# Preparation stage: VectorE sums the DeltaNet squares of the next tile ahead of the rotary part of this one

## What was changed

The sum of the DeltaNet squares of tile t+1 moves, in VectorE's order alone, from behind the rotary part and the split of tile t to ahead of them. No instruction is added or removed, and the other engines' orders stay.

```diff
-                pipeline(dve, turn, scale, finish, sum_dn)
+                def turn_and_sum(u, t, n):
+                    turn(u, t, n)
+                    sum_dn(u, t, n)
+                pipeline(dve, turn_and_sum, scale, finish)
```

## What the kernel has to compute

```python
tables = axial_rope_tables(T)
aq = apply_axial_rope(rms_norm(aq.reshape(B, T, N_Q_HEADS, HEAD_DIM), q_norm_g), tables)
ak = apply_axial_rope(rms_norm(ak.reshape(B, T, N_KV_HEADS, HEAD_DIM), k_norm_g), tables)
...
def l2_normalise(x):
    return x * lax.rsqrt(jnp.sum(x * x, axis=-1, keepdims=True) + EPS)
...
dq = l2_normalise(dq.reshape(B, T, N_DN_HEADS, DN_HEAD_DIM))
dk = l2_normalise(dk.reshape(B, T, N_DN_HEADS, DN_HEAD_DIM))
```

## Where the time went without the edit

| | us |
|---|---|
| median of 3 runs | 2818.0 |
| lowest and highest run | 2817.81, 2824.57 |
| the profiled execution's own time | 2825.52 |
| its span in the profile | 2823.7 |

### Its profile

The page is one execution under the profiler, slowest core; times in us unless marked ns, Lnnn a source line. Parts: engine busy times, 40 slices in busy tenths (PEclk is TensorE's granted clock), DMA queues, the critical chain, the costliest instruction groups (busy, mean ns, idle before and its releaser), DMA issues. The chain is left out here.

```text
span 2823.7 us, 39729 instructions
## 1 busy us (share of the span) xinstructions
PE 2517.4 (89%) x13948; PEld 2285.2 (81%) x13948; DVE 1905.2 (67%) x3630; ACT 1312.8 (46%) x2480; POOL 318.5 (11%) x346
## 2 busy tenths in 40 slices
PE   4999999995669996989896979959999999999998
PEld 4899989994557775889884758759999998888887
DVE  6689879984768886665553443368888776565464
ACT  4465434443558873565343213335555554333342
POOL 0110000004720002111102313200000000000000
PEclk7999999997779997888798989979999999999999
DMA  3354433436610003232225574456557556456474
GB/s 115 129 171 129 162 98 122 131 119 171 196 43 12 12 12 118 78 108 78 106 84 186 182 243 150 156 176 190 163 153 227 165 164 199 163 156 218 151 243 144
DMA packets 337119, 396.84 MB, mean 141 GB/s; under 512 B 28800, under 2 KB 274432, under 8 KB 331968
## 3 DMA queue, kind: packets, MB, share of 16 engines
q1 hardware_dynamic: 303408, 371.72, 41.3%
q10 hardware_dynamic: 33552, 23.04, 2.5%
HBM read 269.38 MB, written 124.55 MB: 140 GB/s over the span
## 5 line engine op out<-in xcount | busy, mean ns | idle before, releaser
L389 PE MATMUL proj_ps<-x_hi,win_hi 128*128 128x384 f32 x1064 | 362.9, 341 | 37.4 <-DVE win_lo L573 22.3
L389 PE MATMUL proj_ps<-x_lo,win_hi 128*128 128x384 f32 x1064 | 360.1, 338 | 0.0
L389 PE MATMUL proj_ps<-x_hi,win_lo 128*128 128x384 f32 x1064 | 360.0, 338 | 0.0
L2388 PE MATMUL ff_ps<-ffx_hi,w_hi 128*128 128x384 f32 x896 | 304.0, 339 | 39.4 <-DVE w_lo L2459 28.1
L2388 PE MATMUL ff_ps<-ffx_hi,w_lo 128*128 128x384 f32 x896 | 302.7, 338 | 0.0
L2388 PE MATMUL ff_ps<-ffx_lo,w_hi 128*128 128x384 f32 x896 | 302.7, 338 | 0.0
L2775 PE MATMUL ff_ps<-w_hi,hid_lo 128*128 128x512 f32 x672 | 261.4, 389 | 0.0
L2775 PE MATMUL ff_ps<-w_lo,hid_hi 128*128 128x512 f32 x672 | 261.4, 389 | 0.0
L2775 PE MATMUL ff_ps<-w_hi,hid_hi 128*128 128x512 f32 x672 | 261.4, 389 | 0.0
L389 PEld LDWEIGHTS proj_ps<-x_hi,win_hi 128*128 128x128 f32 x1064 | 203.3, 191 | 41.6 <-DVE x_lo L577 22.8
L2856 DVE TENSOR_TENSOR hid_lo<-hid_raw,hid_hi 128x1024 fp32r<-128x1024 f32 x84 | 102.8, 1224 | 179.7 <-ACT hid_hi L2785 179.7
(11 more groups left out here) (305 smaller groups left out, 5576.3 us busy)
## 6 DMA issues: line engine op xcount, KB each, us to landing
s_hq_s<-ff_stage SPq DMA_DIRECT2D x32, 1344.0 KB, 6.2
hid_raw<-s_hq_s SPq DMA_DIRECT2D x84, 512.0 KB, 4.3
win_raw<-in_w_in SPq DMA_DIRECT2D x38, 1024.0 KB, 5.4
w_raw<-in_w_ff_in SPq DMA_DIRECT2D x32, 1024.0 KB, 5.6
pack_in<-s_dn_s SPq DMA_DIRECT2D x24, 1024.0 KB, 7.1
w_raw<-in_w_ff_out SPq DMA_DIRECT2D x16, 1024.0 KB, 7.1
w_part<-in_w_ff_out SPq DMA_DIRECT2D x16, 1024.0 KB, 6.8
s_gate_s<-proj_stage SPq DMA_DIRECT2D x32, 384.0 KB, 6.0
```

The costliest lines, as they stand in the source:

```text
L389: mm = pe.matmul(out, w[:, q, k], x[:, q, k], start=k == 0 and first == 0, stop=k == KH - 1 and first == 2)
L2388: mm = pe.matmul(out, w[:, q, k], x[:, q, k], start=fresh and k == 0 and first == 0, stop=k == KH - 1 and first == 2, skip_group_check=not ...
```

## Measured

Slower: a run takes 0.83% more time than it did.

The changed kernel takes 2845.06 us (median of 5 runs, 2829.19 to 2850.96) against 2821.03 us for the kernel before (median of 5 runs, the three shown above among them). The ratio is 1.0083, with a 95% interval of 1.0059 to 1.0108: slower, by 24.0 us between the medians and by some 23 by the ratio.

What follows compares the result with a forecast made beforehand. The prediction took a new circle through TensorE's order to bound the preparation: ten full tiles at 12.7 instead of 10.43 us give +23, the first split some 3 more, the last tile some 2 back, together +24: 2842 us, range 2831 to 2850.

Steps and rivals of the forecast that it cites:

- The circle's sum: Preparation, split to split: 4.4 + 2.8 + 1.0 + 1.4 + 3.4 = 13.0 us, or about 11.9 with transposes at the higher clock.
- the first term: TensorE, from the split's end through turning back q and k and turning the next tile's attention features: 4.4 us.
- The 12.7: Time in us taken for each of ten full preparation tiles, against 10.43 before, giving +23 us.
- The ends: Preparation's first split comes some 3 us later; the last tile, with no next tile to wait for, gives back some 2.
- The other side: Next tile's squares ready when VectorE comes, so VectorE alone bounds the cycle: 2802 us; faster by over 0.3%, chance 0.03.
- the closed hole of 16.6 us: VectorE's wait for GpSimd's power of the DeltaNet sums, 16.6 us in twelve tiles, which the change closes.
- TensorE's longer pauses: Longer pauses of TensorE in the preparation, given as the reason for taking 12.7 us a tile between 11.9 and 13.0.

## Looking back

### Why the prediction was right

**The main cause.** Summing the DeltaNet squares ahead of the rotary part closes a circle through the fixed orders of VectorE and TensorE. VectorE's split of tile t now waits for the squares of tile t+1; TensorE transposes tile t+1 only behind turning back q and k of tile t-1, for which it waits for that tile's split. So from split to split everything stands in one line, and a tile of the preparation takes 12.48 us instead of 10.43: from the first to the last of twelve squarings 137.3 us instead of 114.7. It is shown by taking TensorE's wait for the split out of the circle: with q and k turned back one step later, and VectorE in the changed order, the stretch was 112.5 us and the kernel took 2818.31 us, ratio 1.0005 (0.9984 to 1.0025), where the change alone gave 1.0083 (1.0059 to 1.0108).

The Trainium skill says in "Trainium Architecture — The Big Picture", section "Inside one NeuronCore", that each engine has its own instruction stream and that the engines synchronize only through semaphores. This case agrees: no instruction was added or removed (VectorE has 3630 before and after, busy for 1905.2 and 1905.1 us), only the order of one stream changed, and 22.6 us came of it.

**The circle's sum, 11.9 to 13.0 us.** Predicted from the traces before the run: 4.4 us from the split to the end of the next tile's attention transposes, 2.8 or 1.5 for the 12 DeltaNet transposes by the clock, 1.0 for the square, 1.4 for the sum, 3.4 for rotary and split. Measured in one tile of the changed kernel, split to split: 720.90 to 733.73, 12.83 us. In that tile the first term was 4.95 us (to 725.85), the transposes 2.05, the square 1.02, sum and its two small steps 1.4, and the rotary part 3.4. The 12.7 that was taken for a full tile is to be held against the mean from split to split over the ten full tiles, 12.87 us (11.84 to 13.67); the 12.48 between squarings also counts a first interval that waits for no split. The term that was too small is the first, 4.4 us, read from a tile in which TensorE's clock was 0.60 in that stretch: four tiles took 13.6 to 13.7 us, above the circle's upper bound of 13.0, and in the one of them that ends at 772.89, with a granted clock of 0.50 from the split to the end of the transposes, the first term was 4.95 us and the 12 transposes 2.82.

**Where the wait shows.** The forecast spoke of VectorE waiting for squares. Most of the wait stands one step earlier, ahead of `v_heads`, VectorE's first step on the next tile (25.0 us before, 60.8 after), since VectorE first needs ScalarE's copies of the same tile's attention features, and these stand behind the same TensorE wait; ahead of the sum itself it is only 7.2 us. Of the 60.8 and the 25.0 us, 19.8 stand ahead of the first tile in both kernels. A short wait at the moved sum doesn't mean that the circle was open.

**The ends.** The first split was to come 3 us later and the whole to cost 24: the last instruction of the first split starts at 680.5 us before and 683.4 after, that of the last at 795.9 and 819.8, 23.9 us later. The parts came out like the forecast's as well: 2.9 us at the first split (3 forecast), 23.7 over the ten full tiles (23), and 2.8 given back by the last tile (2), which took 7.57 us instead of 10.34. The barrier passes it on: attention's first transposes start at 820.5 us before and 843.0 after.

**The other side.** The strongest way to a faster kernel was that the squares would be there in time, so that VectorE alone bounded the tile and the closed hole of 16.6 us (VectorE waiting for GpSimd's power) was won, for 2802 us. The hole closed, to 0.8 us, and yet this didn't come. The hole was not VectorE's only one, as the forecast had it: before, it also waited 5.1 us for ScalarE's copies of the attention features (without the first tile), 4.5 for GpSimd's rotary product and 3.4 for ScalarE's squares of those features. And even with the circle broken the change won nothing, 112.5 us against 112.0 with VectorE's old order and the same TensorE order. VectorE then waited 24.9 us for the squares instead of 0.6, since from its scaling of tile t it still has to wait for the 12 transposes of tile t+1, which need the PSUM that the scaling reads, and their squaring. Before, these ran beneath VectorE's attention sums, rotary part and split of tile t, at no cost: in one tile the transposes from 716.62 us on and the square to 720.47, while VectorE reached the end of the split only at 722.22. The power stood bare. The change makes the rotary part cover the power, and lays the transposes and the square bare in its place.

This last result hangs on TensorE's clock. With the circle broken and the changed order a tile took 9.5 us from split to split in the three tiles whose 12 transposes took 1.5 us, and 10.8 in the seven where they took 2.8; with VectorE's old order the ten full tiles took 10.2 in mean (9.8 to 10.4), with transposes of 2.8 in all of them. Whether the change would win with TensorE at the higher clock throughout was not tried.

**The clock.** In the forecast TensorE's longer pauses were to bring more of the lower clock. The granted clock over the squarings fell from 0.78 to 0.70. With 16 more transposes per tile in the pause, of data that nothing uses, it rose to 0.84 and the stretch fell from 137.3 to 128.4 us, so the clock holds at most 8.9 us of the loss, and the 13.7 that are left above before come of the circle at a clock that is even higher than before. The ten full tiles then took 12.0 us in mean, beside the forecast's 11.9 for the higher clock. The Trainium skill's "TensorE: Matmul & The Clock Gate", section "Part 1: The HAM clock gate (the "warmup" mystery)", says that "the default state is throttled, and activity releases the throttle"; these clocks agree.

### What to carry to other kernels

When one engine's step is moved ahead of another, follow what the moved step waits for through every other engine's order, back to what the engine itself has yet to do: if it comes back to a step that now stands behind it, the sum along that circle is the new time of a turn. A wait that a change removes is won only if nothing else takes its place: ask what the part that covers it now had been covering before. And where one phase's time changes from execution to execution, compare the changed phase in the traces, not the spans.

### What was not expected of the hardware

The DeltaNet phase, which no run here changes, differs by 18 us between executions, and goes with the granted clock. The view of a stretch from the phase's first matmul to the next phase's, for the kernel before and for the changed one:

```profile
1078.00:1497.00 419.00, 361.74 (x2677) 338.67 (x2675) 259.93 (x1308) 199.15 (x580) 70.34 (x69) 0.82 0.28 97
```

```profile
1101.00:1502.00 401.00, 338.79 (x2676) 317.19 (x2675) 260.29 (x1307) 199.05 (x579) 70.18 (x69) 0.88 0.30 102
```

The phase took about 401 us at a granted clock of 0.88 in the profiled run of the changed kernel and 419 at 0.82 in that of before, which hid the 22.5 us lost ahead of it. It isn't the change's doing: with VectorE's changed order and TensorE's transposes freed from the wait for the split it took 403 us at 0.88, with these and VectorE's old order 415 at 0.84, and with the change and TensorE's pause filled 416 at 0.84. Twenty runs of the kernel before spread from 2804.39 to 2826.52 us, the quickest at a mean granted clock of 0.942 and the slowest at 0.933. The Trainium skill's "TensorE: Matmul & The Clock Gate", in the same Part 1, calls the number of slow matmuls at the start of one and the same kernel run-variable; no run here shows that start, but here it is a phase in the middle that varies, by 18 us. What tips one execution to the higher clock was not tried.
